# Expert stage: eight transposes moved from the front of the down-projection to its middle

**Profiler page.** How to read it: one execution, slowest core, us unless ns; L and a number is a source line. 1 busy time by engine, 2 the same in 40 slices (tenths; PEclk the granted TensorE clock), 3 DMA queues, 4 the chain that set the end, 5 groups by cost and what they waited for, 6 DMA issues and landing times. The chain is left out here.

```text
span 1654.3 us, 27723 instructions
## 1 busy us (share of the span) xinstructions
PE 1593.5 (96%) x9504; PEld 1370.5 (83%) x9505; DVE 1100.4 (67%) x1788; ACT 831.0 (50%) x1337; POOL 276.4 (17%) x396
## 2 busy tenths in 40 slices
PE   7989999899999999999978999999999999999995
PEld 7989999798999989998856888888888888888862
DVE  4556766464655546553688966569996558799967
ACT  3134443544444443122143855558885557688853
POOL 0000000000000000003332322223232223233321
PEclk9999999999999999999987999999999999999997
DMA  5310010411111115542255966579996677999966
GB/s 216 81 58 27 27 39 14 167 61 47 60 59 52 53 41 206 170 144 73 63 191 201 408 268 252 216 300 410 408 414 259 237 277 294 376 416 405 413 261 256
DMA packets 65433, 327.43 MB, mean 198 GB/s; under 512 B 8016, under 2 KB 14800, under 8 KB 38704
## 3 DMA queue, kind: packets, MB, share of 16 engines
q1 hardware_dynamic: 52592, 280.68, 44.2%
q0 software_dynamic: 11808, 43.00, 7.2%
q10 hardware_dynamic: 960, 2.75, 0.7%
HBM read 280.88 MB, written 42.76 MB: 196 GB/s over the span
## 5 line engine op out<-in xcount | busy, mean ns | idle before, releaser
L1901 DVE TENSOR_TENSOR we_lo<-we_raw,we_hi 128x1024 fp32r<-128x1024 f32 x384 | 447.6, 1220 | 8.9 <-ACT we_hi L1394 6.8
L1394 ACT ACTIVATE we_hi<-we_raw 128x1024 fp32r<-128x1024 f32 x384 | 377.7, 1051 | 8.4 <-DMA we_raw<-w_moe 4.4
L1055 PE MATMUL ps<-we_hi,xb_hi 128*128 128x512 f32 x640 | 254.4, 398 | 2.2 <-DVE xb_lo L1982 2.0
L1057 PE MATMUL ps<-we_hi,xb_lo 128*128 128x512 f32 x640 | 251.4, 393 | 0.0
L1056 PE MATMUL ps<-we_lo,xb_hi 128*128 128x512 f32 x640 | 250.4, 391 | 0.0
L593 PE MATMUL ps<-xT_hi,win_hi 128*128 128x358 f32 (+1 forms) x432 | 145.3, 336 | 8.3 <-DVE win_lo L1495 8.3
L1055 PEld LDWEIGHTS ps<-we_hi,xb_hi 128*128 128x128 f32 x640 | 120.9, 189 | 27.4 <-DVE xb_lo L1982 2.4
L594 PE MATMUL ps<-xT_lo,win_hi 128*128 128x358 f32 (+1 forms) x432 | 142.6, 330 | 0.0
L1057 PEld LDWEIGHTS ps<-we_hi,xb_lo 128*128 128x128 f32 x640 | 120.5, 188 | 26.3
L595 PE MATMUL ps<-xT_hi,win_lo 128*128 128x358 f32 (+1 forms) x432 | 142.3, 329 | 0.0
L1056 PEld LDWEIGHTS ps<-we_lo,xb_hi 128*128 128x128 f32 x640 | 120.8, 189 | 25.1
(11 more groups left out here) (357 smaller groups left out, 3111.1 us busy)
## 6 DMA issues: line engine op xcount, KB each, us to landing
we_raw<-w_moe SPq DMA_DIRECT2D x192, 1024.0 KB, 7.3
win_raw<-w_u SPq DMA_DIRECT2D x18, 512.0 KB, 3.6
gates<-sgt SPq DMA_DIRECT2D x48, 176.0 KB, 1.8
back<-gates SPq DMA_DIRECT2D x8, 1056.0 KB, 6.0
wgate_raw<-w_mix SPq DMA_DIRECT2D x16, 512.0 KB, 3.6
yg<-y_rows SPq DMA_DIRECT2D x8, 1024.0 KB, 8.9
xT_raw<-xT SPq DMA_DIRECT2D x8, 536.0 KB, 8.3
kvb<-U SPq DMA_DIRECT2D x1, 4224.0 KB, 16.0
```

What stands on the lines that cost most here:

```text
L1055: pe.matmul(o, xb_hi[:, k, :], e_hi[half][:, c], start=k == 0, stop=False)
L1057: last = pe.matmul(o, xb_lo[:, k, :], e_hi[half][:, c], start=False, stop=k == KD - 1)
L1394: act.activation(e_hi[n][:, c], e_raw[n][:, c], ACT.Copy).then_inc(s("d_hi" if n == 2 else "e_hi"), 1)
L1901: dve.tensor_tensor(e_lo[n][:, c], e_raw[n][:, c], as_f32(e_hi[n][:, c]), ALU.subtract).then_inc(s("d_split" if n == 2 else "e_split"), 1)
```

**Timings so far.**

| what | value |
|---|---|
| median of three runs | 1655.21 us (1654.89 to 1656.15) |
| the profiled execution's own time | 1656.12 us |
| its span | 1654.3 us |
| PE busy over the span | 1593.5 us (96%) |
| DVE busy, ACT busy over the span | 1100.4 us (67%), 831.0 us (50%) |
| expert stage, window 1300 to 1450 us: PE busy | 150.00 of 150.00 us, granted clock 1.00 |
| the same window: DVE, ACT busy, DMA share | 103.25 us, 97.35 us, 0.82 |
| window 1450 to 1594 us: PE, DVE, ACT busy, DMA share | 144.00, 132.34, 120.71 us, 0.97 |
| start of `turn_x` in two blocks that follow each other, by the chain | 1218.15 and 1236.02 us |

**Computes.**

```python
def hier_moe(h, lp):
    ...                                    # each row: one group of 4, then 2 of its 8 experts
    xb = jnp.zeros((n_blocks * MOE_BLOCK, h.shape[1]), h.dtype).at[dest].set(h[tok_s])
    def expert_block(a):
        xblk, e = a                        # 128 rows of 1024; w_gate, w_up 1024x512; w_down 512x1024
        return (jax.nn.silu(xblk @ lp['w_gate'][e]) * (xblk @ lp['w_up'][e])) @ lp['w_down'][e]
    yb = lax.map(expert_block, (xb.reshape(n_blocks, MOE_BLOCK, -1), block_e))
    return jax.ops.segment_sum(yb[dest] * w_s[:, None], tok_s, num_segments=n_tok)
```

**Patch.** On PE, `turn_x(b + 1)` moves from before the down-projection's first step to before its third, right behind `turn_h(b, 1)`, which moves from before the second step to before the third. ACT and DVE take the results in that order: `h` of half 1 first, then `x`. DVE's program for a new expert had this order already, so there only the loop for further blocks of the same expert and the first block are edited.

```diff
@@ PE, block_mm
-                turn_x(b + 1)
                 if not first:
                     pe.wait_ge(s("y_read"), 2 * b)
                 for k in range(4):
-                    if k == 1:
+                    if k == 2:
                         turn_h(b, 1)
+                        turn_x(b + 1)
                     if k % 2 == 0:
                         pe.wait_ge(s("hb_split"), 2 * b + (k // 2 + 1))
                     pe.wait_ge(s("d_split"), 4 * e + (k + 1))
@@ ACT, new_expert
                 silu(1, b)
+                round_h(1, b)
                 round_x(b + 1)
-                round_h(1, b)
                 return (None if first else last), b
@@ ACT, more_blocks
                         silu(1, more)
+                        round_h(1, more)
                         round_x(more + 1)
-                        round_h(1, more)
@@ DVE, more_blocks
                         hidden(1, more, False)
+                        rest_h(1, more)
                         rest_x(more + 1)
-                        rest_h(1, more)
@@ DVE, first block
             hidden(1, 0, True)
+            rest_h(1, 0)
             rest_x(1)
-            rest_h(1, 0)
```

**Effect.** Change in run time: +1.8%.

The changed kernel takes 1685.44 us (median of four runs, 1683.67 to 1686.56) against 1655.05 us before (1654.29 to 1656.15): 30.4 us more, ratio 1.0181, 95% interval 1.0169 to 1.0193. Its profiled execution took 1683.67 us, with a span of 1681.9 us. The granted clock of TensorE (PE) over the span is 0.984 against 0.982 before, so the clock isn't the reason.

What follows compares the result with a forecast made beforehand. PE was taken to bound the kernel, never idling in the expert stage, so the change could gain nothing. Delays of 23 us at 31 expert changes and 2 us in 9 other blocks gave 1655 + 25 = 1680 us, within 1665 to 1690.

Steps and rivals of the forecast that it cites:

- this chain: Late rows delay ACT's and DVE's first weight piece: 0.75 us in each of 31 blocks changing expert, 23 us, first cost included.
- The split of the hidden values' second half: First cost, pair's start to `hb_lo`: 1.25 us, covered only by ten transposes; PE waits some 0.2 us per block.
- The prediction's 25 us: Expert stage's total loss: 23 us in 31 blocks that change expert plus 2 us in the other 9.
- the delay doesn't grow: Expert stage: DVE idles enough before its later waits to catch up within the block, so no growth between blocks.
- The way in which the change could have ended faster, denser matmuls: PE's matmul distance of 0.235 us falls by 0.005 us, first piece in time: 1641 us; faster had chance 0.04.

**Why the prediction was right.**

The prediction was 1680 us (1665 to 1690), slower; measured were 1685.44 us against 1655.05.

**Main cause: the eight transposes of the next rows come later, and with them everything that stands behind them on ACT and DVE.** A block that changes expert took 18.67 us instead of 17.87, and 31 x 0.80 = 24.8 us of the 30.4 are that. In the expert stage PE idled before only at the start (2.8 us in 878 to 1000 us, none from there to 1594), so moving its work could gain nothing. In the changed kernel the next expert's first weight piece, which PE needs for the next block's first matmul, is rounded by ACT and subtracted by DVE only behind the rows; from the start of the eight to that matmul is 4.41 us, and the eight now start too near to the end of the block. PE waits for that piece at all 31 changes of expert. The pair below is the two transposes of the hidden values' second half. With the eight moved and the pair left where it was, the kernel took 1689.2 us; with the eight and the pair before the second step instead of the third, and all else as in the change, it took 1663.7 us, without that wait but for the first change of expert.

**The first piece costs 0.44 us per change of expert (18.67 against 18.24 us a block).** The prediction named this chain, transposes, ACT's rounding of the rows, ACT's piece, DVE's piece, and gave it 0.75 us together with the cost below (its own times, 1225.45 less 1224.67, give 0.78). Measured together are 0.80 us. A second hold was missing there: with ACT's part of the piece cut to 32 of 1024 columns, a block fell only from 18.67 to 18.48 us (1679.6 us in all), so for 0.24 us of the 0.44 something else holds DVE's part up nearly as long. DVE's subtractions of the rows cut alone changed nothing (1685.2 us), and both cuts gave 18.48 us too (1678.3 us), with DVE starting the piece 2.9 us after the start of the eight in both kernels. So shortening DVE's work on the rows as well brings nothing more back: something else then holds the piece just as long behind the late rows, and its cause stays open. How much a shorter subtraction of the piece itself would bring back wasn't measured.

**The split of the hidden values' second half (into high and low part) costs 0.37 us in a block that keeps its expert, predicted was 0.2.** Its two transposes now stand right before the matmuls that need them, 1.39 us are needed from the pair's start to the first such matmul, and the eight cover all but 0.37 us of it. The prediction had the 1.25 us up to the end of DVE's subtraction, but not the 0.13 us from there to PE. That is a term that was mis-sized: in the 9 blocks that keep their expert it gives 3.3 us instead of 2. With the pair moved alone, and nothing to cover it, every block took 19.10 us and the kernel 1704.8 us, 49.6 us more than before. In the blocks that change expert this term isn't an addition to the first: PE would wait for the piece anyway, and with the pair back in its place those blocks didn't get shorter.

**Left out of the prediction: the first change of expert,** whose wait went from 0.6 to 2.7 us. That block got 2.48 us longer instead of 0.80, and the one behind it 0.98. The trace shows DVE placing the rows there, in three more operations that end 0.87 us ahead of the piece; that they are why it is longer wasn't tried. With 1.9 us for these two, 31 x 0.80 + 9 x 0.37 + 1.9 = 30.0 us stand against 30.4 measured. The prediction's 25 us were thus short by 1.9 us here, by 1.3 us for the blocks that keep their expert, and by 1.8 us at the changes (23 us against 24.8).

**Right as predicted: the delay doesn't grow.** From the third change of expert on, such blocks stay at 18.66 to 18.70 us to the end of the stage. The way in which the change could have ended faster, denser matmuls, didn't come: matmuls of the down-projection start 0.23 us apart in both kernels.

**Not seen in the prediction:** in their old place the eight also hid a third wait, that of the pair for the hidden values. With pair and eight before the second step PE waited for them at every change of expert, which cost 0.27 us a block (1.35 at the first); that kernel took 8.5 us more than before. The changed kernel doesn't pay this, because its pair stands a step later.

**What to carry to other kernels.**

Work of a saturated engine that others consume is not free to move: look up what the consumers do behind it, and measure the distance from the moved work to the next thing that the engine itself will wait for (here 4.41 us are needed; the kernel before had 6.68, and the changed one would have 4.06 without that wait). Filler work in front of a dependent step may cover more than one wait at a time; when it moves, each wait that it covered has to be costed anew. When one operation on a late chain is cut and less than the wait comes back, look for a second hold from the same origin before giving up the cause, and test it as well: here the candidate, DVE's work on the rows, brought nothing back when it was cut too.

**What the runs showed of the hardware that was not expected.**

- After a stall PE's first matmul has a row of 0.49 to 0.51 us instead of 0.39, and the next starts 0.33 us behind it instead of 0.23. Nearly the same is seen behind a group of transposes without a stall (0.47 and 0.31 us in the kernel before). A wait thus costs some 0.10 us more than its own length (in the changed kernel L1055, the next block's first matmul, starts 0.59 us behind the matmul ahead of it instead of 0.24, which is 0.35 us, and the block is 0.44 us longer).
- A wait of a few tenths for DVE's result can stand as "issue" in the weight load's line. In the changed kernel and in the one with the pair moved alone it ended 0.13 us after DVE's `hb_lo` (the low part of the hidden values); only where it was 1.24 us long did the matmul's line name `hb_lo`.
- With both cuts, DVE's subtractions of the rows and ACT's piece, DVE stood 0.55 us between the rows and the next expert's first piece, waiting for nothing that the profile shows. With ACT's piece cut alone the piece followed the rows at once (1217.41), and yet no earlier after the eight. That the time is there too, under the rows, is likely but not shown.
